# One-hot gates of four tokens by one comparison and one product in place of eight operations

### What does this kernel compute?

```python
def peer_ffn(x, w_q, subkeys, u_tab, v_tab):
    ...
    def one_block(xb):
        q = jnp.einsum('td,de->te', xb, w_q).reshape(PEER_BLOCK, PEER_HEADS, 2, PEER_DQ // 2)
        s = jnp.einsum('thpc,hpkc->thpk', q, subkeys).astype(F32)
        v1, i1 = lax.top_k(s[:, :, 0], PEER_TOPK)
        v2, i2 = lax.top_k(s[:, :, 1], PEER_TOPK)
        ...
        top_s, sel = lax.top_k(cand, PEER_TOPK)
        eidx = jnp.take_along_axis(cidx, sel, axis=-1).reshape(PEER_BLOCK, PEER_HEADS * PEER_TOPK)
        gates = jax.nn.softmax(top_s, axis=-1).reshape(PEER_BLOCK, PEER_HEADS * PEER_TOPK)
        h = jax.nn.gelu(jnp.einsum('td,ted->te', xb, u_tab[eidx]).astype(F32))
        w = (gates * h).astype(xb.dtype)
        return jnp.einsum('te,ted->td', w, v_tab[eidx])
```

### What was edited?

The rows of a group (4 tokens, 2 pieces, 128 columns each) were made by eight operations of 128 columns, each of which compares with the token's row index and multiplies with a piece of the gate. Now one operation of 512 columns compares for all four tokens and writes a float16 mask; one of 1024 columns multiplies the mask, broadcast over the two pieces, with the gates, broadcast along the columns. The comparison reads `iota` in PSUM and the indices in SBUF; the product reads the mask (float16) and the gates (float32), both in SBUF. There is one mask; `link` makes the product wait for the comparison, and from the second group on the comparison waits for the product before.

```diff
@@ -2097,6 +2097,7 @@
         late = pick[:].rearrange("p a b n -> p (a b n)")
+        mask = late[:, NB * GROUP * P // 2:(NB + 1) * GROUP * P // 2].bitcast(F16).rearrange("p (k n) -> p k n", k=GROUP)
         cols = late[:, 0:NB * GROUP * P // 2].bitcast(F16).rearrange("p (b k n) -> p b k n", b=NB, k=GROUP)
@@ -2450,12 +2451,13 @@
-                for k in range(GROUP):
-                    token = slice(g * GROUP + k, g * GROUP + k + 1)
-                    for w in range(PIECES):
-                        last = nc.vector.tensor_scalar(rows[:, g % NB, w, k, :], iota, selT[:, 0, token],
-                                                       gate_parts[:, w, token], ALU.is_equal, ALU.mult)
-                last.then_inc(s_r, 1)
+                some, both = slice(g * GROUP, (g + 1) * GROUP), [P, PIECES, GROUP, P]
+                if g:
+                    dve.wait_ge(s_r, g)
+                link(nc.vector.tensor_tensor(mask, iota.unsqueeze(1).to_broadcast(shape),
+                                             selT[:, 0, some].unsqueeze(2).to_broadcast(shape), ALU.is_equal))
+                nc.vector.tensor_tensor(rows[:, g % NB], mask.unsqueeze(1).to_broadcast(both),
+                                        gate_parts[:, :, some].unsqueeze(3).to_broadcast(both), ALU.mult).then_inc(s_r, 1)
```

### Where does the old version spend its time?

The page is one execution under the profiler, slowest core; times in us unless marked ns, Lnnn a source line. Parts: engine busy times, 40 slices in busy tenths (PEclk is TensorE's granted clock), DMA queues, the critical chain, the costliest instruction groups (busy, mean ns, idle before and its releaser), DMA issues.

```text
span 2216.2 us, 45729 instructions
## 1 busy us (share of the span) xinstructions
PE 2176.6 (98%) x15517; PEld 1963.3 (89%) x15517; DVE 1684.8 (76%) x3908; ACT 1315.2 (59%) x3002; POOL 1010.9 (46%) x820
## 2 busy tenths in 40 slices
PE   8989999999999999999999999999999999999999
PEld 8879799999999877888888989999999998788887
DVE  7866489979999856666656656999799996566666
ACT  6444475557777555555566545645777765555555
POOL 6764447987777600000043344689877773000000
PEclk9999999999999999999999999999999999999999
DMA  7548554554444665555546584545544447555554
GB/s 262 161 150 329 195 175 160 171 171 159 156 153 153 227 200 180 189 184 186 189 164 181 195 348 143 166 167 171 170 154 153 155 151 256 181 188 187 184 188 134
DMA packets 112422, 409.32 MB, mean 185 GB/s; under 512 B 16553, under 2 KB 18769, under 8 KB 107089
## 3 DMA queue, kind: packets, MB, share of 16 engines
q1 hardware_dynamic: 107744, 391.45, 52.6%
q0 software_dynamic: 4528, 15.86, 2.2%
HBM read 397.11 MB, written 10.14 MB: 184 GB/s over the span
## 4 chain that ended last, share of the span: by engine, by line
PE 62%; DVE 16%; POOL 7%; issue 4%; ACT 3%; DMA 1%; POOLq 0%; ACTq 0%; DVEq 0%
PE banks L2706 10%; PE banks L2707 10%; PE banks L2708 10%; DVE one_hot_gates L2456 7%; POOL slab_ring_lo L2148 6%; PE banks L2199 6%; PE banks L2200 5%; PE banks L2201 5%; PE banks L294 3%; PE banks L295 3%; PE banks L296 3%; DVE slab_ring_lo L270 2%; DVE expert_activations L2473 2%; PE banks L2221 1%; DVE expert_activations L2464 1%
## 5 line engine op out<-in xcount | busy, mean ns | idle before, releaser
L2148 POOL TENSOR_TENSOR slab_ring_lo<-slab_ring,u_hi 128x512 fp32r<-128x512 f32 x504 | 662.8, 1339 | 167.9 <-ACT u_hi L2253 166.9
L2199 PE MATMUL banks<-operand_hi,u_hi 128*128 128x264 f32 x2016 | 584.9, 290 | 1.6 <-POOL slab_ring_lo L2148 1.6
L2201 PE MATMUL banks<-operand_hi,slab_ring_lo 128*128 128x264 f32 x2048 | 583.4, 285 | 0.0
L2200 PE MATMUL banks<-operand_lo,u_hi 128*128 128x264 f32 x2016 | 573.5, 284 | 0.0
L270 POOL TENSOR_TENSOR slab_ring_lo<-slab_ring,slab_hi 128x512 fp32r<-128x512 f32 x162 | 215.7, 1336 | 604.7 <-ACT slab_hi L260 603.8
L2650 DVE TENSOR_TENSOR operand_lo<-slab_ring,operand_hi 128x512 fp32r<-128x512 f32 x508 | 350.0, 691 | 127.5 <-ACT operand_hi L2610 124.0
L2706 PE MATMUL banks<-operand_hi,w_hi 128*128 128x512 f32 x1000 | 398.3, 398 | 2.2 <-DVE w_lo L2646 2.1
L2707 PE MATMUL banks<-operand_hi,w_lo 128*128 128x512 f32 x1000 | 396.3, 396 | 0.0
L2708 PE MATMUL banks<-operand_lo,w_hi 128*128 128x512 f32 x1000 | 396.3, 396 | 0.0
L2253 ACT ACTIVATE u_hi<-slab_ring 128x512 fp32r<-128x512 f32 x504 | 317.5, 631 | 117.8 <-PE banks L2201 115.9
L2201 PEld LDWEIGHTS banks<-operand_hi,slab_ring_lo 128*128 128x128 f32 x2048 | 385.5, 188 | 0.0
(11 more groups left out here) (443 smaller groups left out, 3787.0 us busy)
## 6 DMA issues: line engine op xcount, KB each, us to landing
slab_ring<-in_u SPq DMA_DIRECT2D x256, 512.0 KB, 3.3
slab_ring<-in_v SPq DMA_DIRECT2D x256, 512.0 KB, 4.3
slab_ring<-in_proj SPq DMA_DIRECT2D x144, 512.0 KB, 3.6
cache_k_T<-in_cache_k SPq DMA_DIRECT2D x16, 1024.0 KB, 8.8
cache_v<-in_cache_v SPq DMA_DIRECT2D x16, 1024.0 KB, 11.4
memory_T<-in_mem POOLq DMA_DIRECT2D x2, 1024.0 KB, 6.2
sample_state<-in_state POOLq DMA_DIRECT2D x8, 256.0 KB, 4.4
out_mem_k_out<-mem_k_T SPq DMA_DIRECT2D x16, 128.0 KB, 3.2
```

The lines of the kernel that those rows point to most:

```text
L2148: nc.gpsimd.tensor_tensor(step.ring_lo[:, s, g * HC:(g + 1) * HC, :], step.slab(s)[:, g * HC:(g + 1) * HC, :], part[:, buf].bitcast(F32), ...
L2199: nc.tensor.matmul(bank, part[:, buf, k, :], xh[:, c, :], start=(c == 0), stop=False)
L2200: nc.tensor.matmul(bank, part[:, buf, k, :], xl[:, c, :], start=False, stop=False)
L2201: last = nc.tensor.matmul(bank, step.ring_lo[:, s, c, :], xh[:, c, :], start=False, stop=(c == DC - 1))
```

### How fast was the old version?

| | |
|---|---|
| time, median of 3 runs | 2214.39 us (2213.85 to 2216.89) |
| the profiled execution's own time | 2217.97 us |
| its span in the profile | 2216.2 us |
| TensorE products busy | 2176.6 us, 98% |
| VectorE busy | 1684.8 us, 76% |
| ScalarE busy | 1315.2 us, 59% |
| GpSimd busy | 1010.9 us, 46% |
| mean granted TensorE clock | 0.998 of full speed |
| the 1024-fold one-hot operation (line 2456) | 336.3 us busy, 395 ns mean |

### What was expected?

TensorE bounds the gate stage at first, 3.4 us a slab; exclusive VectorE and GpSimd work of 3.7 to 4.0 us exceeds it, costing say 56 us over 128 slabs, less 5: 51 us slower, 2265 us, range 2218 to 2310.

### Did it help?

The edit cost 2.4% of the run time.

| | before | after |
|---|---|---|
| median time | 2215.64 us (2213.85 to 2217.0) | 2270.04 us (2267.26 to 2272.03) |
| span of the profiled execution | 2216.2 us | 2270.3 us |

The changed kernel is slower by 54.4 us; the ratio of the times is 1.0235, with a 95% interval of 1.0222 to 1.0247. The granted clock is 0.998 of full speed in both.

A forecast was written before the change was run, and what follows sets the result against it.

The forecast's parts named there:

- the exclusion: Gate stage: VectorE operations reading two SBUF tensors and GpSimd's subtractions exclude each other; 3.7 to 4.0 us a slab.
- some 7% of an operation outside its hold: Gate stage: some 7% of an operation does not exclude the other engine, making the exclusive work 3.7 us, not 4.0.
- VectorE's own sum: Gate stage, VectorE alone: comparison 0.67 us, wait 0.1, product 1.2, together 2.0 us in place of 2.6, a gain.
- The term that was mis-sized: Gate stage: exclusive work exceeds TensorE's time by 0.3 to 0.6 us for 128 slabs, 38 to 77 us, say 56.
- TensorE's 3.4 us: Gate stage: TensorE's time for a slab with a group, 3.39 us, from 189 products in 20 us, 32 a slab.
- the forecast's 51 us: Whole kernel: predicted slowdown, 56 us lost in the gate stages less the 5 us VectorE costs there today.
- The other side: Gate stage: product fits between subtractions, buffers absorb delays, only today's 5 us goes: 2209.5 us; chance of faster 0.13.
- VectorE's lateness at the stage's end: End of the gate stage before the change: VectorE costs 2 to 3 us a layer, 5 us in all.

### Why was the prediction right in direction and size, and which step was not?

**The main cause.** The change is slower by 54.4 us because the new product of 1024 columns reads both its tensors from SBUF, and such an operation of VectorE and GpSimd's subtraction of the low parts hold each other up. With the gates read from PSUM in place of SBUF, and all else as changed, the kernel took 2212.36 us, against 2270.04 us with the change as it was made: the place of that one operand is worth the whole loss. With GpSimd's subtractions in the stage cut to half their columns the changed kernel took 2213.64 us; the same cut took the kernel before from 2217.11 us only to 2210.66 us. With a second operation moved to two SBUF tensors the changed kernel took 2333.1 us.

**How the exclusion was read from the trace before.** The forecast took it from the longest records: a subtraction of normally 1.29 us that had taken 3.44 us, and a two-tensor product of 2.29 us that had taken 3.48 us, while operations with an operand in PSUM stayed at their length. That was right. After the change, in the first layer's stage, the subtraction's mean went from 1.30 to 1.70 us. Both lines are from groups of instructions between 500 and 720 us, before and after (busy us, mean ns, then idle before them):

```profile
L2148 POOL TENSOR_TENSOR slab_ring_lo<-slab_ring,u_hi 128x512 fp32r<-128x512 f32 x130 | 166.8, 1303 | 55.1 <-ACT u_hi L2253 54.8
```

```profile
L2149 POOL TENSOR_TENSOR slab_ring_lo<-slab_ring,u_hi 128x512 fp32r<-128x512 f32 x120 | 200.8, 1703 | 21.8 <-ACT u_hi L2254 21.8
```

The Trainium skill's page "SBUF — State Buffer", section "SBUF: two separate sides", says that a VectorE operation with two SBUF inputs and a GpSimd operation that reads SBUF lock a pair of ports against each other: whichever starts first has it for the whole instruction, and the other blocks. These runs agree: with one operand in PSUM the product's 128 records lie between 1220 and 1223 ns, with both in SBUF between 1224 and 2374 ns. The longest product thus waited 1150 ns, somewhat less than a whole subtraction of 1297 ns. The forecast had put some 7% of an operation outside its hold, which points the same way; no run tried that by itself.

**VectorE's own sum.** The forecast put the pair of operations at 0.67 + 0.1 + 1.2 = 2.0 us against 2.63 us for the eight. Undisturbed, they measured 0.68 us, a start of the product 0.71 us behind that of the comparison, and 1.22 us: 1.9 us. The sum was right.

**The term that was mis-sized.** The forecast summed what excludes each other in a slab, 3.7 to 4.0 us, set it against TensorE's 3.4 us, and charged the 0.3 to 0.6 us to all 128 slabs with a group. The excess was put too low, and it was charged to slabs in which nothing was lost. In the changed kernel a slab with a group took 4.2 us around 640 us, 0.8 us over TensorE's pace; and in the first 60 us of the stage it cost TensorE next to nothing, 554 products against 557. The two errors offset each other: the loss is 54.4 / 128 = 0.43 us a slab with a group on average. That the total came out near the forecast's 51 us is in part luck.

- Summed with the durations measured, two subtractions, the product and the gating product (VectorE's multiplication of a slab's activations with the gates so far) are 2 x 1.29 + 1.22 + 0.30 = 4.1 us. So the upper figure of 4.0 us was nearly the slab's time; it had the gating product at 0.2 us, and the 3.7 us was too low. The rest of the way to 4.2 us was not tried by itself.
- The waits stand in VectorE's program order. Around 640 us GpSimd was already waiting when a product ended and went next, so the gating product, 0.30 us of work at 152 columns in the trace before, took 1.39 us (between 500 and 720 us, 50 of 55 took over 0.9 us); then the comparison and the multiplication with PSUM operands ran beside the subtractions, and every other product took 0.57 us more. That is 1.1 + 0.3 = 1.4 us of waiting in 4.2 us; without it VectorE would need 2.8 us, less than TensorE's 3.4. From 560 to 760 us VectorE was busy for 198.39 of 200 us, its waits included, and GpSimd for 170.12.
- The loss came late because VectorE makes the rows three groups ahead, a lead that the sum left out. The product of the third group ended 7.7 us before TensorE took up its rows, that of the nineteenth 0.1 us before (products on VectorE, then the first matmuls with their rows):

```profile
499.11 2.24 DVE L2459 TENSOR_TENSOR one_hot_gates<-selections,squares 128x1024 f16<-128x1024 f16 x1
509.07 0.40 PE L2222 MATMUL banks<-selections,one_hot_gates 128*128 128x128 f16 x4
...
566.14 1.22 DVE L2459 TENSOR_TENSOR one_hot_gates<-selections,squares 128x1024 f16<-128x1024 f16 x1
567.42 0.45 PE L2222 MATMUL banks<-selections,one_hot_gates 128*128 128x128 f16 x5
```

- Over the whole first stage the 64 products on VectorE began 4.20 us apart on average (494.12 to 758.98 us). TensorE had taken a group every 3.72 us before (500.16 to 734.78 us): not 3.4, as the 64 groups lie in 70 slabs and those without a group give VectorE time. An estimate from these figures, 64 x 0.48 us less the 6.5 us by which the first group's rows were ahead, gives about 24 us a layer; 26.6 us were measured in the first.

**The other side.** The forecast named 2209.5 us for the case in which the product fits between the subtractions and the buffers ahead take up the delays, since VectorE's lateness at the stage's end then cost about 5 us. The buffers did take them up, but only for the first 18 groups or so; the product did not fit. The price was near: with the gates in PSUM the kernel was faster than before by 4.8 us by the medians and 6 us by the ratio (0.9973, interval 0.9963 to 0.9983), and TensorE started 181 products between 720 and 740 us, in place of 168.

### What carries over to other kernels?

Before merging small operations of VectorE into one, look at where the inputs lie: a comparison with an operand in PSUM ran beside GpSimd without delay (673 to 691 ns), a product with both tensors in SBUF did not. Then add up, for a slab, GpSimd's subtractions and VectorE's operations with both inputs in SBUF. With the change this was 4.1 us, over TensorE's 3.4, and 54 us were lost. With the gates in PSUM it was 2 x 1.29 + 0.30 = 2.9 us, and nothing was lost; with the comparison in SBUF too it was 4.1 + 0.67 = 4.8 us, and the loss about doubled. Records much longer than the median of the same shape showed the exclusion here even where no wait is listed. A free corner of a PSUM bank for one operand turned a loss of 54 us into a gain of some 5 us.

### What was not expected of the hardware?

- The larger part of the waiting fell on an instruction that the change did not touch: the gating product's median went from 0.43 to 1.33 us. Around 640 us, when the product ended, the subtraction that was already waiting went first, not VectorE's next operation.
- An operand in PSUM cost the product nothing: 1220 ns, against 1224 ns at best with both tensors in SBUF.
